# A streaming encoder layer on eight cores: the sample's rows of pass 0 handled on their own, two of their conv chunks by VectorE taps

### What is the reference?

```python
h = rmsnorm(x, g_mix);  z = h @ w_in + b_in            # a_lin, a_gate, u, v, g_a, g_b
glu = a_lin * sigmoid(a_gate)
yc = depthwise_causal(concat([conv_hist, glu]), w_dw, b_dw)     # 31 taps, 512 channels
y_a = silu(layernorm(yc, ln_a_g, ln_a_b)) @ w_a_out + b_a_out
vn = layernorm(v, ln_v_g, ln_v_b)
y_b = (u * spatial_gating(vn, w_s, b_s)) @ w_b_out     # lower-triangular 128x128 per group
x = x + (sigmoid(g_a) * y_a + sigmoid(g_b) * y_b) @ w_o
gu = rmsnorm(x, g_ffn) @ w_ffn_in
x = x + (silu(gu[..., :D_FF]) * gu[..., D_FF:]) @ w_ffn_out;  y = rmsnorm(x, g_final)
# outputs: y_prompt, y_sample, both conv states (last 30 glu rows), vn of the sample
```

### What does the change do?

In pass 0 the sample's rows leave the common sequence. Their conv chunks 1 and 2 become 62 VectorE taps (chunk 3 stays with TensorE, chunk 0 with the taps); their rows are transposed and normalised, projected and merged on their own, the projection behind `u` of block 1. At the start, `u` stands ahead of `v`, the second half of the squares is added up earlier, and the sample's input is loaded later. Some loads and stores of SyncE's queue take other places. At the end, the first two output groups of the last pass are computed side by side, and the last scaling is split between VectorE and ScalarE.

```diff
# order of banks, and TensorE
-        order += [("v", m, i) for m, i in tiles(0)]
         order += [("u", m, i) for i in range(4) for m in ITERS[0]]
-        order += [("cv", 0, 1), ("cv", 0, 2), ("rs1", 1, 0), ("cv", 0, 3), ("cv", S, 0)]
+        order += [("v", m, i) for m, i in tiles(0)]
+        order += [("cv", 0, 1), ("cv", 0, 2), ("cv", 0, 3), ("rs1", 1, 0), ("cv", S, 0)]
...
             for c in range(8):
-                for m in M:
-                    order += [("ao", m, c), ("bo", m, c)]
+                if t == 0 and c == 4:
+                    order += yt_keys(S)
+                order += [("ao", t, c), ("bo", t, c)]
+            if t == 0:
+                order += sa_keys(S)
             if more:
                 order += [("u", t + 1, i) for i in range(4)]
+            if t == 0:
+                for c in range(8):
+                    order += [("ao", S, c), ("bo", S, c)]
...
-            for j, cc in enumerate(DG):
-                for k in range(KW):
-                    ins = pe.matmul(
-                        ps[:, b, j * 128:(j + 1) * 128], lhsT=diag[cc][:, k, :],
+            for k in range(KW):
+                ins = pe.matmul(
+                    psf(b, 128), lhsT=diag[3][:, k, :],
...
+                def first_wo_pair():
+                    pair = [(take_bank("wo", t, h), (W0, W1)[h]) for h in range(2)]
+                    for kcs in (range(7), range(7, 8)):
+                        for b, W in pair:
+                            for kc in kcs:
+                                pe.wait_ge(s_mg, 8 * ORD[t] + kc + 1)
...
# the taps
         for k in range(KW):
-            for cc in range(4):
-                if cc not in DG:
-                    TAPS[0].append((0, cc, k))
-                    TAPS[0].append((S, cc, k))
-                for t in range(1, NIT):
-                    TAPS[t].append((t, cc, k))
+            TAPS[0] += [(0, 0, k), (S, 0, k)]
+            for t in range(1, NIT):
+                TAPS[t] += [(t, cc, k) for cc in range(4)]
+        TAPS[0] += [(S, cc, k) for k in range(KW) for cc in (1, 2)]
# VectorE
             half_adds(0, range(1, 8))
+            half_adds(1, range(1, 4))
             half_roots(0)
-            half_adds(1, range(1, 4))
+            half_adds(1, range(4, 8))
             dve.wait_ge(c_g, 1)
             half_h(0, range(4))
-            half_adds(1, range(4, 8))
+            half_roots(1)
             half_h(0, range(4, 8))
-            half_roots(1)
             half_h(1, range(8))
...
-            conv_to(0, len(TAPS[0]))
+            conv_to(0, 2 * KW)
...
-                conv_to(t, len(TAPS[t]))
+                conv_to(t, len(TAPS[t]) if t > 0 else 2 * KW + 8)
                 if t > 0:
                     norm3(*tiles(t - 1)[0])
                 conv_stats(t)
+                if t == 0:
+                    conv_to(0, 2 * KW + 14)
...
                 if t == 0:
+                    conv_to(0, len(TAPS[0]) - 8)
                     dve.wait_ge(ev_["rowsum"], 1)
...
+                if t == 0:
+                    conv_to(0, len(TAPS[0]))
                 for c in range(8):
+                    merge(t, c)
+                    if t == 0 and c == 3:
+                        conv_stats(S)
+                    if t == 0 and c == 4:
+                        conv_shift(S)
+                if t == 0:
+                    for c in range(8):
+                        merge(S, c)
# the DMA queues
+            sp.wait_ge(d_half[0], 16)
             sp.dma_start(out=xts_sb, in_=xts).then_inc(d_xts, 16)
-            sp.wait_ge(d_x0[3], 16)
...
-                if (t, name) == (0, "gb1"):
+                if (t, name) == (1, "v"):
                     sp.wait_ge(s_vn2, 1)
                     sp.dma_start(out=svo[:, :], in_=vnf[:]).then_inc(d_svo, 16)
...
-                if t >= 0 and name == ("gb1" if t == 0 else "b_out" if t < LAST else "wo1"):
+                if t >= 0 and name == ("u" if t == 0 else "b_out" if t < LAST else "wo1"):
                     ... # xa <- xp, xs; gffb; gfb
# the last output tiles: VectorE scales columns 512 to 1023, ScalarE scales and stores 0 to 511
+                act.activation(out=xa[:, i, 0:512], in_=xa[:, i, 0:512], func=AF.Identity,
+                               scale=rs_[:, 2, i:i + 1]).then_inc(s_yfin, 1)
```

More of the change, by code:

```diff
@@ L338, in sgu_keys, with yt_keys, sa_keys @@
             return out
[L340 to L348, removed]
+        def yt_keys(m):
+            return [("yt", m, p) for p in range((nt(m) + 1) // 2)]
+        def sa_keys(m):
+            return [("sa", m, q) for q in range(2 if m != S else 1)] if m not in MID else []
+        ROOT_NO = {m: i + 1 for i, m in enumerate(SEQUENCE)}
+        order = [("rs0", 0, 0), ("rsm", 0, 0), ("rs0", 0, 1), ("rsm", 0, 1)]
         order += [("gate", 0, i) for i in range(4)]
-        order += [("rsm", 0, 1), ("rs0", S, 0)]
-        order += [("lin", 0, i) for i in range(4)]
+        order += [("lin", 0, 0), ("lin", 0, 1), ("rs0", S, 0)]
+        order += [("lin", 0, i) for i in (2, 3)]
         order += [("gate", S, i) for i in range(4)]
         order += [("lin", S, i) for i in range(4)]
+        order += [("u", m, i) for i in range(4) for m in ITERS[0]]
         order += [("v", m, i) for m, i in tiles(0)]
-        order += [("u", m, i) for i in range(4) for m in ITERS[0]]
-        order += [("cv", 0, 1), ("cv", 0, 2), ("rs1", 1, 0), ("cv", 0, 3), ("cv", S, 0)]
+        order += [("cv", 0, 1), ("cv", 0, 2), ("cv", 0, 3), ("rs1", 1, 0), ("cv", S, 0)]
         order += [("gate", 1, i) for i in range(4)]
@@ L636, in rows_of, with conv_rows @@
                 return ycsb[:, :, tcol(m, i)]
[L638 to L643, removed]
+            def conv_rows(m):
+                pe.wait_ge(s_cvs if m == S else s_cvp, conv_done(m))
+                if m in (0, S):
+                    pe.wait_ge(ev_["cv"], 3 if m == 0 else 4)
+                for i in range(nt(m)):
                     if i % 2 == 0:
@@ L675, in spatial, with conv_channels @@
                         ins.then_inc(pe_["sgu"], 1)
[L677 to L690, removed]
+            def conv_channels(m):
+                pe.wait_ge(ev_["yt"], {0: 2, S: 3}.get(m, 5))
+                per = 4 if m == S else 2
+                for cc in range(4):
+                    if cc % per == 0:
+                        b = take_bank("sa", m, cc // per)
+                    for i in range(nt(m)):
+                        k = (cc % per) * nt(m) + i
+                        ins = pe.transpose(out=psb(b)[:, k * 128:(k + 1) * 128],
+                                           in_=yctm[:, SLOTS[m][i], cc * 128:(cc + 1) * 128],
+                                           identity=ident_b[:])
+                    if cc % per == per - 1:
+                        ins.then_inc(pe_["sa"], 1)
             def to_hT(m, i):
@@ L801, in tensor_program @@
             warm(16)
-            half_spread(0)
+            half_spread(0, take_bank("rsm", 0, 0))
             warm(12)
             half_sums(1)
+            spread_bank = take_bank("rsm", 0, 1)
             pe.wait_ge(d_half[0], 16)
@@ L808, in tensor_program @@
             half_gates(0, 0)
-            half_spread(1)
+            half_spread(1, spread_bank)
             W = weights(-1, "a_gate")
@@ L828, in tensor_program @@
                         ins.then_inc(pe_["lin"], 1)
+            pe.wait_ge(s_adds, 7)
+            b = take_bank("rs0", S, 0)
+            pe.matmul(psf(b, 128), lhsT=ones_f[:], rhs=sum0[:, cols(S)], start=True,
+                      stop=True).then_inc(pe_["rs0"], 1)
             for i in (2, 3):
@@ L834, in tensor_program @@
                 project("lin", S, i, Wl, i * 128)
+            u_groups(0)
             W = weights(-1, "v")
@@ L843, in tensor_program @@
                 for k in range(KW):
+                    if cc == 3 and k == 24:
+                        pe.wait_ge(s_rsm1, 1)
+                        br = take_bank("rs1", 1, 0)
+                        pe.matmul(psf(br), lhsT=ones_f[:], rhs=rsb[:, 0:512], start=True,
+                                  stop=True).then_inc(pe_["rs1"], 1)
                     ins = pe.matmul(psf(b), lhsT=diag[cc][:, k, :], rhs=gl[:, cc, k:k + TP],
@@ L906, in tensor_program, with out_pair @@
                 Wb = weights(t, "b_out")
+                def out_pair(m, c):
+                    b = take_bank("ao", m, c)
+                    for kc in range(4):
+                        ins = pe.matmul(psf(b, width(m)), lhsT=Wa[:, kc, c * 128:(c + 1) * 128],
+                                        rhs=sa[:, kc, cols(m)], start=(kc == 0), stop=(kc == 3))
+                    ins.then_inc(pe_["ao"], 1)
+                    b = take_bank("bo", m, c)
+                    for kc in range(4):
+                        ins = pe.matmul(psf(b, width(m)), lhsT=Wb[:, kc, c * 128:(c + 1) * 128],
+                                        rhs=ybin[:, kc, cols(m)], start=(kc == 0), stop=(kc == 3))
+                    ins.then_inc(pe_["bo"], 1)
```

(145 more changed lines are left out.)

63 lines of the change are left out of this document (15 added, 48 removed).

### What does the profiler show before the change?

The page is one execution under the profiler, slowest core; times in us unless marked ns, Lnnn a source line. Parts: engine busy times, 40 slices in busy tenths (PEclk is TensorE's granted clock), DMA queues, the critical chain, the costliest instruction groups (busy, mean ns, idle before and its releaser), DMA issues.

```text
span 3336.4 us, 51831 instructions; the slowest of 8 cores (3327.5 to 3336.4 us)
## 1 busy us (share of the span) xinstructions
PE 3305.8 (99%) x16974; PEld 1574.9 (47%) x16974; DVE 2543.5 (76%) x4164; ACT 989.1 (30%) x1619; POOL 251.7 (8%) x393
## 2 busy tenths in 40 slices
PE   8999999999999999999999999999999999999999
PEld 4554444444444444444444444444444444444454
DVE  7677687786877869687786877869687786877742
ACT  3331332314223241332314223241332314223131
POOL 1000101000010100101000010100101000010000
PEclk9999999999999999999999999999999999999999
DMA  9999897677675777667777666777667777674655
GB/s 211 227 198 181 257 234 189 235 160 235 153 217 202 150 247 170 212 188 182 238 149 245 151 205 216 149 246 165 210 194 166 250 157 241 150 207 173 145 195 115
DMA packets 131461, 651.88 MB, mean 195 GB/s; under 512 B 18304, under 2 KB 21632, under 8 KB 83200
## 3 DMA queue, kind: packets, MB, share of 16 engines
q1 hardware_dynamic: 88384, 493.89, 45.4%
q0 software_dynamic: 42816, 154.68, 27.7%
HBM read 712.13 MB, written 59.07 MB: 231 GB/s over the span
## 4 chain that ended last, share of the span: by engine, by line
PE 92%; DMA 5%; SPq 1%; DVE 1%; issue 0%; ACT 0%; POOL 0%; DVEq 0%; ACTq 0%; POOLq 0%
PE ps L598 55%; PE ps L988 17%; PE ps L937 6%; PE ps L916 3%; PE ps L921 3%; PE ps L624 3%; DMA ring<-wts 2%; PE ps L758 2%; DMA ring<-wscr 1%; DMA wscr<-ring 1%; PE ps L696 1%; PE ps L707 1%; DMA crd<-cs 0%; PE ps L648 0%; PE ps L671 0%
## 5 line engine op out<-in xcount | busy, mean ns | idle before, releaser
L598 PE MATMUL ps<-hT,ring 128*128 128x512 bf16 (+1 forms) x9472 | 1966.1, 369 | 3.1 <-DVE usb L1580 1.3
L598 PEld LDWEIGHTS ps<-hT,ring 128*128 128x128 bf16 x9472 | 900.7, 98 | 1043.3 <-issue 4.6
L1288 DVE SCALAR_TENSOR_TENSOR acc<-gl,vcol,acc 128x512 f32<-128x512 bf16 x1769 | 1209.8, 745 | 0.3 <-issue 0.3
L988 PE MATMUL ps<-ring,RR 128*128 128x512 bf16 x2772 | 601.2, 379 | 3.3 <-DMA ring<-wts 3.3
L1235 ACT ACTIVATE sgt<-ps 128x512 bf16<-128x512 f32 (+1 forms) x374 | 214.5, 578 | 822.1 <-PE ps L598 751.1
L988 PEld LDWEIGHTS ps<-ring,RR 128*128 128x128 bf16 x2772 | 271.0, 98 | 330.6 <-issue 4.2
L1645 DVE TENSOR_TENSOR RR<-ps,sgt 128x512 bf16<-128x512 f32 (+1 forms) x374 | 248.3, 665 | 179.1 <-PE ps L598 141.5
L999 ACT ACTIVATE RR<-ps,vcol 128x512 bf16<-128x512 f32 (+1 forms) x340 | 224.4, 668 | 276.7 <-PE ps L598 275.8
L1728 POOL DMA_DIRECT2D ring<-wts x123 | 88.9, 723 | 2251.0 <-PE ps L598 1939.4
L937 PE MATMUL ps<-ring,hT 128*128 128x512 bf16 x1040 | 227.7, 379 | 0.7 <-DVE hT L1612 0.7
L1051 ACT ACTIVATE junk<-xa 128x1024 bf16<-128x1024 f32 x61 | 64.3, 1054 | 551.2 <-DVE xa L1671 551.2
(11 more groups left out here) (166 smaller groups left out, 1941.6 us busy)
## 6 DMA issues: line engine op xcount, KB each, us to landing
ring<-wscr SPq DMA_DIRECT2D x337, 1024.0 KB, 6.8
ring<-wts POOLq DMA_DIRECT2D x91, 1024.0 KB, 14.4
xa<-xp SPq DMA_DIRECT2D x64, 512.0 KB, 6.5
xT<-xt SPq DMA_DIRECT2D x15, 2048.0 KB, 16.5
yp<-xa POOLq DMA_DIRECT2D x60, 512.0 KB, 9.8
xst<-xp SPq DMA_DIRECT2D x58, 512.0 KB, 9.4
ring<-wts POOLq DMA_DIRECT2D x32, 768.0 KB, 12.0
wscr<-ring SPq DMA_DIRECT2D x23, 1024.0 KB, 14.1
```

Of the source, the lines that this page charges most:

```text
L598: ins = pe.matmul(psf(b, width(m)), lhsT=W[:, kc, w0:w0 + 128], rhs=h[:, kc, cols(m)], start=(kc == 0), stop=(kc == 7))
L988: ins = pe.matmul(psf(b), lhsT=RR[:, j, tcol(m, i)], rhs=W[:, kk, :], start=(j == 0), stop=(j == NJ - 1))
L1288: dve.scalar_tensor_tensor(out=dst, in0=src, scalar=w, in1=a, op0=ALU.mult, op1=ALU.add).then_inc(sig, 1)
```

### What were the times without the change?

| | before |
|---|---|
| time, median of 3 | 3336.36 us (3333.74 to 3336.89) |
| profiled execution's own time | 3337.96 us |
| its span (slowest core; cores 3327.5 to 3336.4) | 3336.4 us |
| granted TensorE clock, mean | 0.998 to 0.999 |
| PE busy | 3305.8 us, 99% |
| DVE busy | 2543.5 us, 76% |
| ACT busy | 989.1 us, 30% |
| POOL busy | 251.7 us, 8% |
| chain that ended last | PE 92%, DMA 5%, DVE 1% |

### What was predicted before the run?

The prediction took TensorE, busy for 99% of the span, to bound the kernel. With 2 us lost up to the output projection and 3.4 won behind it, about 1.5 us faster: 3335 us, within the noise, range 3328 to 3341.

### Did it help?

Slower: a run takes 0.51% more time than it did.

The change made the kernel slower: ratio to before 1.0051, 95% interval 1.0037 to 1.0065, about 17 us. The forecast was 3335 us, within the noise of before.

A forecast was written before the change was run, and what follows sets the result against it.

The forecast's parts named there:

- The taps delay the gating products by 7 us, and TensorE pays nearly all of it: Pass 0, VectorE: gating begins about 19 us after the row sums' product instead of 11.7; TensorE pays nearly all of 7.
- the price of a tap: VectorE in pass 0: one tap lasts 0.35 us, the next starts 0.26 us after it; 40 taps take 10.4 us.
- TensorE reaches the row sums 4.5 us earlier: Front of pass 0: 62 matmuls fewer save 3.75 us, earlier sums of squares 1 us; together some 4.5 us.
- the 1 us that the prediction counted: Start of pass 0: adding up the second half's squares earlier saves 1 us of TensorE's 3.0 us wait for sums.
- The sample's own merge gives back 0.6 us: Pass 0, before the output projection: merging the sample's rows on their own gives back about 0.6 us.
- the net up to the output projection is 2 us lost: Pass 0 up to the output projection: 4.5 + 0.6 - 7, about 2 us lost.
- 2 us come back because half a megabyte of stores leaves pass 0: Pass 0, behind the output projection: fewer stores and a later TensorE cut its weight waits by 2 us.
- those converted weights: Pass 0, behind the output projection: TensorE waits 3.3 us for converted weights, of which 2 us were counted back.
- The tail gives 0.7 us by the split scaling and as much by the first pair: End of last pass: splitting the 1.41 us scaling over two engines saves 0.7 us, interleaving the output projection's first pair as much.
- Its upper end: 3341 us: the taps' delay stays whole, the late sample input stalls TensorE at the front, the weight waits do not shrink.

### Why was the prediction wrong?

The main cause of the loss is that 40 of the sample's new taps stand on VectorE ahead of the gating products for which TensorE is about to wait. VectorE has 10 to 12 us of idle time before the row sums. With the first 40 of the 62 new taps moved there (14 that stood around the statistics, and 26 of these 40) the ratio to before fell from 1.0051 to 1.0024: 9 of the 17 us. Nearly all of the rest went when the moves in the DMA queues were undone as well: then the ratio was 0.9993 (0.9969 to 1.0017). Where a step is judged by the median core, that is the median of the eight cores of one profiled execution before and one after, which lie 11 us apart and not 17.

- *The taps delay the gating products by 7 us, and TensorE pays nearly all of it.* Right in mechanism and size: on core 4 with the change it is 20.6 us from the row sums' product to the first gating product (145.81 less 125.23), on core 0 before 12.9, so 7.7 us more; TensorE came to the `a_out` products 7.3 us later after its row sums (29.4 instead of 22.1 us by the median core). Right too was the price of a tap, 0.26 us: 40 took 10.72. The lower clock behind the wait adds nothing here: on every core TensorE still waited 0.5 to 1.3 us for VectorE at the last gating product.
- *TensorE reaches the row sums 4.5 us earlier.* This step failed, and the sum hung on it. By the median core TensorE did start the sample's convolution 4.6 us earlier (77.2 against 81.8 us), and it ended it after 31 matmuls instead of 93. So it was 8.2 us ahead there (79.2 against 87.4): the start of the pass gained more than the 1 us that the prediction counted. But it started the row sums only 0.8 us earlier (119.4 against 120.2). The gain was lost at the next product, the gate of block 1, whose input VectorE makes. VectorE was busy without a gap for the 15 us up to it and was no earlier than before. Core 3, the timeline of DVE with the change, then before:

```profile
80.44 6.25 DVE L1432 SCALAR_TENSOR_TENSOR hT<-xT,vcol,rsb 128x512 bf16<-128x512 f32 x8
```

```profile
79.40 5.77 DVE L1403 SCALAR_TENSOR_TENSOR hT<-xT,vcol,rsb 128x512 bf16<-128x512 f32 x8
```

  The timeline of PE, with the change:

```profile
78.28 1.96 PE L857 MATMUL ps<-gls,RR 128*128 128x128 bf16 x31
82.19 0.38 PE L602 MATMUL ps<-hT,ring 128*128 128x512 bf16 x1 [1.95 <-DVE hT L1432]
82.86 36.93 PE L602 MATMUL ps<-hT,ring 128*128 128x512 bf16 x223 [0.29 <-DVE hT L1432]
```

  and before:

```profile
86.83 33.15 PE L598 MATMUL ps<-hT,ring 128*128 128x512 bf16 x224
```

  One stretch of core 3 with the change: its length, busy time of PE (instructions), granted clock, DMA share, GB/s.

```profile
80.00:90.00 10.00, 7.30 (x21) 0.66 1.03 280
```

  TensorE waited 2.2 us and then needed 36.93 us for 223 matmuls that take 33.15 us (224 of them) at the full clock: 3.8 us more, nearly all for the lower clock, and more than the wait itself. This is read from the traces; no run took that wait away, and it stood in every kernel tried with the change's start.
- *The sample's own merge gives back 0.6 us, and the net up to the output projection is 2 us lost.* Nothing came back by the merge: from the first `a_out` product to the output projection it was 25.5 us instead of 25.6 by the median core, and the four cores that had waited for no weights there before had taken 24.9. The net was 6.4 us lost (174.3 against 167.9), mainly because the 4.5 us shrank to 0.8: less 0.8, plus 7.3, less 0.1.
- *2 us come back because half a megabyte of stores leaves pass 0.* This failed too. The median core entered pass 1 6.4 us later, about as late as it was at the output projection. The kernel before waited at all for those converted weights on only two cores, so there was little to win. And the stores did not vanish: they and a write-back stand in pass 1 ahead of weights that TensorE waits for. With the 40 taps moved and the hold of pass 0's output stores taken out, the ratio was 1.0018 and all cores waited 0.5 to 3.1 us for the first feed-forward product of pass 1. With the half megabyte of stores and the write-back put back to their old places as well, that wait was gone and the ratio was 0.9993 (1.0007 by medians).
- *Pass 1 was not in the sum at all.* There 4.6 us more were lost by the median core: pass 1's feed-forward started 11.0 us later, pass 1 itself 6.4. Holding back the stores of pass 0's output is one wait in the diff; put alone into the kernel before, it cost 6.3 us (ratio 1.0019, 1.0007 to 1.003), because loads wait for those stores and `u`'s weights stand behind the loads in one queue. The Trainium skill (DMA: Bandwidth & Descriptors, "Anatomy of one DMA — SWDGE (gpsimd) path") says that a DMA's semaphore wait happens on the issuing sequencer before dispatch. The trace agrees: the stores went 9.2 us later and the weights behind the waiting loads 6.5 us later.
- *The tail gives 0.7 us by the split scaling and as much by the first pair.* Neither came. The wait of 0.66 us ahead of the last output projection is gone, but the two waits for ScalarE behind it grew from 0.6 to 0.9 us. The scaling took 0.75 instead of 1.41 us, yet from the last product's first matmul to the end it is 26.0 us (3321.44 to 3347.4) against 25.7 (3310.73 to 3336.4).
- *The range of 3328 to 3341 us.* Its upper end had no term for a lower clock and none for a loss in pass 1. The two were missing terms, not scatter.

What remains open is how much of the 17 us each part holds. Taking out the hold won 4 us with the taps in place and 2 with them moved, by ratios whose intervals reach 4 to 6 us to either side, so neither gain is clear of noise by its time; the hold's cost is clear only where it was put alone into the kernel before. Which of the moved stores and the write-back counts is open.

### What carries over to other kernels?

Before an off-path engine is given work, find in its timeline the wait that the work can fill: 40 taps moved from around and ahead of the gating products into the idle stretch before the row sums gave 9 us back. Making the busiest engine earlier is a gain only up to the next thing that another engine makes for it; look for that engine's own slack there. Every line of a diff that moves a DMA or its wait belongs into the sum: in a queue worked off in order, ask what stands behind it and who waits for that.

### What did the runs show of the hardware?

- Short waits can cost TensorE more than their length. On core 1, waits of 1.43, 0.66 and four of 0.28 to 0.29 us, with one matmul after each of the first five, were followed by a granted clock of 0.50 at 83 to 85 us, or 0.83 in the stretch from 80 to 90 us; 5.12 us in one piece gave 0.50 from 147 to 153 us on core 4. But a wait of 2.73 us on core 6 left the clock at 1.00, and the 32 matmuls behind it took 7.07 us. The Trainium skill (TensorE: Matmul & The Clock Gate, "Part 1: The HAM clock gate") says that the gate follows how busy the engine has recently been and that its levels are 1.2 and 2.4 GHz. The trace agrees: in these places the clock stood at 0.50 or at 1.00, it fell only behind waits, and it was back at 1.00 a few microseconds later.
- A 64 KB load (`wsq`) landed after 37 us on one core and after 23 to 26 us on the other seven, while the DMA share was near 1.0. On the one core it held VectorE up by 8.6 us, and that core was the slowest of the eight in this execution.
